# The first unit of a two-block network by single row blocks, and the transposes of its output one unit later

## The diff under test

In the first FFN's first unit, each of the first four row blocks of weights has its own transfer, and the input comes in four parts. Every row block is split by itself, and VectorE does all the low parts; the second unit's first granule is loaded and split in two halves, and VectorE takes its second granule from GpSimd. TensorE's products are ordered by term, each term with its own wait. The identity matrix is loaded by SyncE's queue, behind the inputs. In the first FFN the transposes of unit 0's output stand in the middle of unit 2, ahead of those of unit 1, and no longer in the middle of unit 1. At the end of the kernel all four stores are issued by SyncE, and `mean_square` waits for VectorE's own chain. The pieces of the final part are renamed, with the same shapes. `ffn_scalar` changes only as shown.

```diff
-FIRST_HI, FIRST_LO, FIRST_XLO = 4, (3, 1), 6
+FIRST_HI, FIRST_LO, FIRST_XLO = 7, (4, 3), 6
...
     def multiply_first(pe, u, banks):
 
+        toks = [slice(t * P, (t + 1) * P) for t in range(NT)]
         for kt in range(KD):
             i, j = divmod(kt, 4)
-            if kt < 4:
-                pe.wait_ge(lo_even, kt + 1)
-            elif kt in (4, 6):
-                pe.wait_ge(lo_odd, kt // 2 - 1)
+            hi, lo = granule(whi, u, i), granule(wlo, u, i)
+            pe.wait_ge(hi_ready, kt + 1)
+            pe.wait_ge(xhi_done, kt + 1)
+            for t in range(NT):
+                pe.matmul(banks[t], xT_hi[:, kt, toks[t]], hi[:, j, :], start=kt == 0, stop=False)
+            pe.wait_ge(lo_odd if i else lo_even, j + 1)
+            for t in range(NT):
+                pe.matmul(banks[t], xT_hi[:, kt, toks[t]], lo[:, j, :], start=False, stop=False)
             pe.wait_ge(xlo_done, kt + 1)
-            hi, lo = granule(whi, u, i), granule(wlo, u, i)
             for t in range(NT):
-                mm = triple(pe, banks[t], xT_hi, xT_lo, kt, t, hi[:, j, :], lo[:, j, :], kt == 0, kt == KD - 1)
+                mm = pe.matmul(banks[t], xT_lo[:, kt, toks[t]], hi[:, j, :], start=False, stop=kt == KD - 1)
             if j == 3:
                 mm.then_inc(gran_done, 1)
...
         if f == 0:
-            load_first(sp, 0, (0,), up_tiles[0], S["first_w0"])
-            load_first(sp, 0, (1,), up_tiles[0], S["first_w1"])
-            load_first(sp, 0, (2, 3), up_tiles[0], raw_ready[0])
-            load_x_first(sp, 2, (4, 8))
+            for kt in range(4):
+                load_first(sp, 0, (kt,), up_tiles[0], S[f"first_w{kt}"] if kt < 3 else raw_ready[0])
+            load_x_first(sp, 3, (4, 8))
             load_first(sp, 1, (0, 1), up_tiles[0], S["second_w"])
             load_first(sp, 1, (2, 3), up_tiles[0], raw_ready[1])
-            for i in range(2):
-                load(sp, units["ffn0.up1"], i, up_tiles[1])
+            load_first(sp, 2, (0, 1), up_tiles[1], S["third_w"], 0)
+            load_first(sp, 2, (2, 3), up_tiles[1], raw_ready[2], 0)
+            load(sp, units["ffn0.up1"], 1, up_tiles[1])
             for half in range(2):
                 load_x(sp, half)
+            sp.dma_start(ident[:, :], w["c_ident"]).then_inc(ident_loaded, 16)
             for dst, src in PARAMS:
                 sp.dma_start(dst, src).then_inc(params_loaded, 16)
         else:
...
-        up(1, halfway=lambda: ffn_hidden_t(pe, f, 0))
-        up(2, halfway=lambda: ffn_hidden_t(pe, f, 1))
+        if f == 0:
+            up(1)
+            up(2, halfway=lambda: (ffn_hidden_t(pe, f, 0), ffn_hidden_t(pe, f, 1)))
+        else:
+            up(1, halfway=lambda: ffn_hidden_t(pe, f, 0))
+            up(2, halfway=lambda: ffn_hidden_t(pe, f, 1))
...
-        split_hi(act, units[f"ffn{f}.up1"], 0)
+        if b:
+            split_hi(act, units[f"ffn{f}.up1"], 0)
         split_hi(act, units[f"ffn{f}.up1"], 1)
         if b == 0:
             square_x(act, 0, 0)
...
         if b:
             rest_xt(dve, b, 1)
-        split_lo(dve, units[f"ffn{f}.up1"], 0)
+            split_lo(dve, units[f"ffn{f}.up1"], 0)
...
-        step(0)
-        if f == 0:
+        if f:
+            step(0)
+        else:
+            wait_lo(pool, units["ffn0.up1"].g + 1)
             reciprocal_rms(pool, 0)
...
     def start_scalar(act):
+        load_x_first(act, 0, (0, 1))
         act.dma_start(gain[:, :, :], w["p_gains"]).then_inc(S["gains_loaded"], 16)
-        load_x_first(act, 0, (0, 2))
-        load_x_first(act, 1, (2, 4))
-        act.dma_start(ident[:, :], w["c_ident"]).then_inc(ident_loaded, 16)
+        load_x_first(act, 1, (1, 2))
+        load_x_first(act, 2, (2, 4))
 
         act.wait_ge(half_const, 2)
         alink(act.activation(junk[:, 0:NT * H1], minus_half[:, :], ACT.Copy))
         await_own(act)
-        split_hi_first(act, 0, (0,), S["first_w0"], hi_ready)
-        act.wait_ge(S["gains_loaded"], 16)
-        act.wait_ge(S["x_first0"], 16)
-        round_first(act, 0)
-        split_hi_first(act, 0, (1,), S["first_w1"], hi_ready)
-        round_first(act, 1)
-        split_hi_first(act, 0, (2,), raw_ready[0], hi_ready)
-        act.wait_ge(S["x_first1"], 16)
-        round_first(act, 2)
-        split_hi_first(act, 0, (3,), raw_ready[0], hi_ready)
-        round_first(act, 3)
-        act.wait_ge(S["x_first2"], 16)
-        split_hi_first(act, 1, (0, 1), S["second_w"], hi_ready)
-        round_first(act, 4)
-        round_first(act, 5)
-        split_hi_first(act, 1, (2, 3), raw_ready[1], hi_ready)
-        round_first(act, 6)
-        round_first(act, 7)
+        weights = (S["first_w0"], S["first_w1"], S["first_w2"], raw_ready[0],
+                   S["second_w"], S["second_w"], raw_ready[1], raw_ready[1])
+        for kt in range(KD):
+            split_hi_first(act, kt // 4, (kt % 4,), weights[kt], hi_ready)
+            if kt == 0:
+                act.wait_ge(S["gains_loaded"], 16)
+            act.wait_ge(S[f"x_first{X_PART[kt]}"], 16)
+            round_first(act, kt)
+        split_hi_first(act, 2, (0, 1), S["third_w"], hi_ready)
+        split_hi_first(act, 2, (2, 3), raw_ready[2], hi_ready)
+
+    X_PART = (0, 1, 2, 2, 3, 3, 3, 3)
 
     def start_vector(dve):
-        for kt in range(4):
-            split_lo_first(dve, 0, (kt,), (hi_ready, kt + 1), lo_even)
+        for kt in range(KD):
+            split_lo_first(dve, kt // 4, (kt % 4,), (hi_ready, kt + 1), lo_odd if kt // 4 else lo_even)
             rest_first(dve, kt)
-        split_lo_first(dve, 1, (0, 1), (hi_ready, 5), lo_odd)
-        for kt in (4, 5, 6, 7):
-            rest_first(dve, kt)
+        split_lo_first(dve, 2, (0, 1), (hi_ready, KD + 1), lo_even)
+        split_lo_first(dve, 2, (2, 3), (hi_ready, KD + 2), lo_even)
+        split_lo(dve, units["ffn0.up1"], 1)
 
     def start_pool(pool):
         pool.memset(ones[:, :], 1.0).then_inc(half_const, 1)
         pool.memset(minus_half[:, :], -0.5).then_inc(half_const, 1)
         pool.wait_ge(half_const, 2)
-        pool.wait_ge(lo_odd, 1)
-        split_lo_first(pool, 1, (2, 3), (hi_ready, 6), lo_odd)
 
     def load_x_first(eng, part, kts):
         c = slice(*kts)
...
+        def mean_square(n, total, so_far):
+            t, _ = OUT_PIECES[n]
+            dve.wait_ge(sq_done, 2 * B_OUT + 2 + n)
+            dwait(dve)
+            dlink(dve.scalar_tensor_tensor(out=msg[:, t:t + 1], in0=total, scalar=1.0 / D, in1=so_far,
+                                           op0=ALU.mult, op1=ALU.add))
+            dwait(dve)
...
         act.wait_ge(S["out_gained"], NT)
         for t in range(NT):
             act.wait_ge(rstd_ready, B_OUT + t + 1)
-            alink(act.activation(out_tile[:, t, FRONT], out_tile[:, t, FRONT], ACT.Copy, scale=rstd[:, t:t + 1]))
-            await_own(act)
-            act.dma_start(out[0, t * P:(t + 1) * P, FRONT], out_tile[:, t, FRONT]).then_inc(out_stored, 16)
+            act.activation(out_tile[:, t, FRONT], out_tile[:, t, FRONT], ACT.Copy,
+                           scale=rstd[:, t:t + 1]).then_inc(S["out_front"], 1)
 
     def finish_sync(sp):
         for t in range(NT):
+            rows = slice(t * P, (t + 1) * P)
             sp.wait_ge(S["out_back"], t + 1)
-            sp.dma_start(out[0, t * P:(t + 1) * P, BACK], out_tile[:, t, BACK]).then_inc(out_stored, 16)
+            sp.dma_start(out[0, rows, BACK], out_tile[:, t, BACK]).then_inc(out_stored, 16)
+            sp.wait_ge(S["out_front"], t + 1)
+            sp.dma_start(out[0, rows, FRONT], out_tile[:, t, FRONT]).then_inc(out_stored, 16)
         sp.wait_ge(out_stored, 16 * 2 * NT)
```

More of the change, by code:

```diff
@@ L272, in first_piece, with load_first @@
         return buf[:, granule, kts[0] * KT:(kts[-1] + 1) * KT]
-    def load_first(sp, granule, kts, tile, signal):
-        at = 4 * granule * KT
+    def load_first(sp, granule, kts, tile, signal, at=None):
+        at = 4 * granule * KT if at is None else at
         sp.dma_start(first_piece(raw, granule, kts), tile[:, at + kts[0] * KT:at + (kts[-1] + 1) * KT]).then_inc(signal, 16)
@@ L2764, in finish_vector, with residual_out, gained @@
     def finish_vector(dve):
[L2766 to L2778, removed]
+        first_done = units["ffn3.down1.2"].g + 2
+        def residual_out(n):
+            t, c = OUT_PIECES[n]
+            dve.wait_ge(gran_done, first_done + n)
+            dve.scalar_tensor_tensor(out=x[:, t, c], in0=acc[:, BACK_AT + t, c.start - 512:c.stop - 512], scalar=0.5,
+                                     in1=x[:, t, c], op0=ALU.mult, op1=ALU.add).then_inc(resid_done, 1)
+        def gained(n):
+            t, c = OUT_PIECES[n]
+            dve.wait_ge(resid_done, 2 * B_OUT + n)
+            dlink(dve.tensor_tensor(out_tile[:, t, c], x[:, t, c], gfinal2_row[:, c], ALU.mult))
+        def mean_square(n, total, so_far):
[5 more added lines that the diff above has]
+            dwait(dve)
         def scaled(t):
@@ L2795, in finish_vector @@
```

(16 more changed lines are left out.)

## The computation

```python
def swiglu(u, w_gate, w_up, w_down):          # cut to what it computes
    return (silu(u @ w_gate) * (u @ w_up)) @ w_down

x = x + 0.5 * swiglu(rmsnorm(x, ffn1_norm[l]), ffn1_w_gate[l], ffn1_w_up[l], ffn1_w_down[l])
...
return rmsnorm_2(h, final_norm)
```

## Baseline

| what | value |
|---|---|
| median of 3 runs | 1380.24 us (1380.14 to 1380.27) |
| time of the profiled execution | 1380.15 us |
| its span, first to last instruction | 1378.1 us |
| TensorE products busy | 1360.6 us (99%) |
| ScalarE busy | 711.0 us (52%) |
| VectorE busy | 608.3 us (44%) |
| GpSimd busy | 546.2 us (40%) |
| mean granted TensorE clock | 0.999 |

### Its profile

One profiled execution on the slowest core, in us unless ns is written; L12 is line 12 of the kernel. 1 busy time (PEld: TensorE's weight loads), 2 busy tenths in 40 slices (PEclk: granted clock), 3 DMA queues, 4 the chain that ended last, 5 costly groups with the idle time before them and its releaser, 6 DMA issues.

```text
span 1378.1 us, 16547 instructions
## 1 busy us (share of the span) xinstructions
PE 1360.6 (99%) x6522; PEld 1130.2 (82%) x6522; DVE 608.3 (44%) x730; ACT 711.0 (52%) x916; POOL 546.2 (40%) x190
## 2 busy tenths in 40 slices
PE   8999999999999999999999999999999999999997
PEld 6888888888888887888888888888888888888886
DVE  4333345864333444333336659754334421433334
ACT  6444347435444445444347787657433644644432
POOL 2444343353544444444543331035524431444443
PEclk9999999999999999999999999999999999999999
DMA  9655553323555445555554655345744542655550
GB/s 359 217 183 183 183 184 122 123 79 136 198 183 183 168 170 203 201 187 191 188 193 153 217 180 184 122 156 181 273 163 175 181 156 91 205 201 188 183 183 31
DMA packets 38225, 243.16 MB, mean 176 GB/s; under 512 B 5872, under 2 KB 6288, under 8 KB 10256
## 3 DMA queue, kind: packets, MB, share of 16 engines
q1 hardware_dynamic: 35968, 234.66, 49.5%
q10 hardware_dynamic: 2192, 7.60, 1.5%
HBM read 241.16 MB, written 1.08 MB: 176 GB/s over the span
## 4 chain that ended last, share of the span: by engine, by line
PE 92%; DVE 3%; ACT 2%; SPq 1%; DMA 1%; issue 0%; POOL 0%; ACTq 0%; DVEq 0%
PE acc L325 28%; PE acc L327 27%; PE acc L326 27%; PE work L926 2%; PE work L841 1%; PE work L523 1%; SPq L495 1%; PE work L1741 1%; DVE wlo L306 1%; PE work L364 1%; DVE conv_out L875 1%; DMA raw<-in_t_ffn_up 1%; PE work L2485 1%; PE work L2460 1%; ACT whi L301 0%
## 5 line engine op out<-in xcount | busy, mean ns | idle before, releaser
L306 POOL TENSOR_TENSOR wlo<-raw,whi 128x2048 fp32r<-128x2048 f32 (+1 forms) x105 | 487.5, 4646 | 653.4 <-ACT whi L301 642.3
L325 PE MATMUL acc<-whi,xT 128*128 128x512 f32 x1152 | 460.2, 399 | 5.5 <-DVE xT L292 3.4
L301 ACT ACTIVATE whi<-raw 128x2048 fp32r<-128x2048 f32 x222 | 416.0, 1886 | 91.9 <-PE acc L327 85.9
L327 PE MATMUL acc<-whi,xT 128*128 128x512 f32 x1152 | 449.7, 390 | 0.0
L326 PE MATMUL acc<-wlo,xT 128*128 128x512 f32 x1152 | 448.8, 390 | 0.0
L306 DVE TENSOR_TENSOR wlo<-raw,whi 128x2048 fp32r<-128x2048 f32 x117 | 301.6, 2578 | 246.6 <-ACT whi L301 246.6
L325 PEld LDWEIGHTS acc<-whi,xT 128*128 128x128 f32 x1152 | 216.5, 188 | 51.5 <-issue 3.9
L327 PEld LDWEIGHTS acc<-whi,xT 128*128 128x128 f32 x1152 | 216.2, 188 | 46.3
L326 PEld LDWEIGHTS acc<-wlo,xT 128*128 128x128 f32 x1152 | 216.7, 188 | 41.6 <-issue 0.2
L325 PE MATMUL acc<-whi,hid_hi 128*128 128x512 f32 x352 | 137.6, 391 | 0.0
L327 PE MATMUL acc<-whi,hid_lo 128*128 128x512 f32 x352 | 137.0, 389 | 0.0
(11 more groups left out here) (362 smaller groups left out, 1287.9 us busy)
## 6 DMA issues: line engine op xcount, KB each, us to landing
raw<-in_t_ffn_up SPq DMA_DIRECT2D x86, 1024.0 KB, 5.0
raw<-in_t_m_in SPq DMA_DIRECT2D x52, 1024.0 KB, 5.1
raw<-in_t_ffn_down SPq DMA_DIRECT2D x40, 1024.0 KB, 4.9
raw<-in_t_m_os SPq DMA_DIRECT2D x8, 1024.0 KB, 4.8
raw<-in_t_xa_kv SPq DMA_DIRECT2D x8, 1024.0 KB, 5.0
raw<-in_t_ffn_down SPq DMA_DIRECT2D x8, 512.0 KB, 3.5
raw<-in_t_m_out SPq DMA_DIRECT2D x4, 1024.0 KB, 5.1
sum_rows<-row_scratch ACTq DMA_DIRECT2D x4, 1024.0 KB, 4.8
```

The costliest lines, as they stand in the source:

```text
L301: act.activation(granule(whi, u, i), granule(raw, u, i), ACT.Copy).then_inc(hi_ready, 1)
L306: eng.tensor_tensor(granule(wlo, u, i), granule(raw, u, i), granule(whi, u, i).bitcast(F32), ALU.subtract).then_inc(lo_odd if g % 2 else l ...
L325: pe.matmul(to, xhi[:, kt, tok], hi, start=first, stop=False)
L327: return pe.matmul(to, xlo[:, kt, tok], hi, start=False, stop=last)
```

## On the chip

The edit cost 0.74% of the run time.

The changed kernel takes 1390.37 us (median of 6 runs, 1389.58 to 1391.21) against 1380.14 us before (also 6 runs): the ratio is 1.0074 (95% interval 1.0064 to 1.0085), slower by about 10.2 us. The profiled execution spans 1388.4 us, against 1378.1 us.

The account below looks back on a forecast made before the run. TensorE was taken to bound the kernel where the change acts: 1380.2 + 7.2 (wait) + 0.5 (later start) + 0.3 (end) = 1388.2 us, leaned to 1388.6 for a possible half clock, range 1386.8 to 1391.0.

Parts of the forecast that it names:

- The size of the wait: Third unit's second granule: TensorE, needing it at 39.64, waits about 7.2 us behind the moved transposes, rounding, split and subtraction.
- a return at half clock: Idle TensorE might return with a few products at 0.46 instead of 0.23 us, adding 1 to 2 us; leaned to 1388.6.
- the others: The summed terms: 7.2 us wait at the third unit, 0.5 us later start there, 0.3 us at the kernel's end.
- The first unit's gain: Gain of about 1 us, lost at third unit's first granule, whose weights keep its start near 33.5, perhaps 0.5 us later.
- The end of the kernel: At the kernel's end, stores in one queue and one more wait cost about 0.3 us.
- The strongest way to end not slower: ScalarE's split does not wait behind that rounding; the first unit's gain reaches the end, 1379.4 us; faster 0.02, same 0.04.

## Review

### Why the prediction was right

- **Main cause.** The kernel is 10.2 us slower because the transposes of the first unit's output were moved to the middle of the third unit, while ScalarE's program still rounds them before it splits that unit's second granule of weights. ScalarE idles 8.79 us with the split undone, GpSimd's 4.5 us subtraction follows it, and TensorE gets the granule at 47.28 instead of 39.64 us. With the transposes put back alone, and all the rest of the change kept, the kernel took 1381.16 us, 9.2 us less. That is shown.
- **The size of the wait.** It was forecast as 7.2 us, by reading how long the next unit's granule took in the same place before: transposes at 39.20, rounding at 39.68, split at 40.17, subtraction from 42.16 for 4.61 us. It measured 7.08 us. The pattern of one turn, put one unit earlier, gave the number.
- **Two parts of that wait.** With ScalarE's split put ahead of the rounding, and the rest of the change kept, the kernel took 1383.62 us, 6.75 us less; the products went on at 42.32 instead of 47.28. So the order on ScalarE is not all: the two sets of transposes now stand side by side, and those of the second unit's output wait for a SiLU and a product that can start only after the rounding and the rest of the first. The prediction did not tell these apart; the 2.7 us (42.32 against 39.64) hid behind the longer wait for the granule.
- **The clock, the term that was mis-sized.** The prediction called a return at half clock possible, priced it at 1 to 2 us for "a few products", and counted only 0.4 us of it. The granted clock did fall to 0.50, the 1.2 GHz level, and about a dozen products behind the wait started 0.43 instead of 0.23 us apart: up to 2.53 us in the trace. With 25 extra products of 128x128 placed in the wait the clock stayed at 1.00 and the kernel took 1388.26 us, so about 2.1 us of the measured time is the clock. This term makes up the 1.8 us between the 1388.6 us forecast and the 1390.37 us measured; the others came out 0.2 us below their forecast together.
- **The two rates.** The Trainium skill's page "TensorE: Matmul & The Clock Gate", in Part 1, gives two levels, and start-to-start times of 426.7 ns (cold) and 215.7 ns (warm) for 512 columns. This case's trace agrees with 0.43 us at a granted clock of 0.50, and shows a little more, 0.23 us, at 1.00; here the measured 0.23 us counts.
- **The first unit's gain.** The forecast was that it is lost at the third unit's first granule, whose weights come no earlier, and that TensorE gets there up to 0.5 us later. The gain was lost and the number held: the third unit's middle comes 0.56 us later than before. But in the profile of the changed kernel it came about in another way, and the number is in part luck. The first unit did wait less (2.0 instead of 3.4 us), and its last products start at 18.57 us. Then TensorE waited 2.4 us for the identity matrix, which the change had put behind other transfers and which landed 13.4 us after its issue: this was not foreseen. TensorE's program waits for that matrix ahead of the second unit, though the first transposes that use it now come in the third. Behind this wait the granted clock was 0.57 (mean of 21 to 25 us), and TensorE came to the third unit's granule at 34.16, after it was ready at 33.77, without a wait. So the weights, at 29.53 instead of 29.10 us, did not set the time there. In the profile of the kernel with the 25 extra products the clock did not fall in that place, and TensorE did wait 0.75 us for the granule, until 33.88, as forecast.
- **The end of the kernel.** Its new waits and its single queue of stores were forecast at 0.3 us and cost 0.13 us in the trace.
- **The other side.** The strongest way to end not slower was that ScalarE's split does not wait behind the rounding, at 1379.4 us. The trace shows that it does: the split starts at 40.73, right behind the rounding at 40.23.

### What to carry to other kernels

When work of one engine is moved later, look in the program of every engine that waits for it: what stands behind that wait is moved too, wanted or not. Price it by an existing turn of the same loop that has the work in that place. Where TensorE gets a new wait, ask what the clock will cost behind it: here up to 2.5 us behind a wait of 7 us, and nothing behind one of 2.2 us, while waits of 2.4 us went both ways. And do not bring work forward into a wall: an earlier start with a longer wait behind it ended 2.5 us later here.

### What the runs showed of the hardware that was not expected

An earlier start made the kernel slower. With the identity matrix loaded early and the rest of the change kept, TensorE began the second unit 2.0 us sooner, waited 3.4 us for the third instead, and came back at a granted clock of 0.57 (mean of 34 to 38 us): 1392.88 us against 1390.37.

Similar waits did not always let the clock fall. Behind the 2.4 us wait for the identity matrix the granted clock was 0.57 from 21 to 25 us in the changed kernel's profile, and 0.58 in that of the kernel with the transposes put back, whose wait was 2.5 us. In the profile of the kernel with extra products, whose program is the same up to there, the same 2.4 us left it at 1.00. What decides between them stays open. The times of the runs say nothing on it: the changed kernel's 6 runs lie 1.6 us apart, but so, with 1.5 us, do the 16 runs of the kernel before that were taken beside the experiments.
